# First key projection and decay/beta inputs made from raw activations, row factors applied to their results

### What does this kernel compute?

```python
def rmsnorm(x, w):
    xf = x.astype(jnp.float32)
    y = xf * lax.rsqrt(jnp.mean(xf * xf, axis=-1, keepdims=True) + EPS)
    return (y * w.astype(jnp.float32)).astype(x.dtype)
...
h = rmsnorm(x, norm_w)
proj = jnp.einsum('bsd,de->bse', h, w_in)
lru_x, lru_z, dn_qkv, dn_z, dn_b, dn_a = jnp.split(proj, SPLITS, axis=-1)
...
qkv = jax.nn.silu(causal_dwconv(dn_qkv, dn_conv_w)).astype(f32)
q, k, v = jnp.split(qkv, [DN_KEY_DIM, 2 * DN_KEY_DIM], axis=-1)
beta = jax.nn.sigmoid(dn_b.astype(f32))
g = -jnp.exp(dn_A_log.astype(f32)) * jax.nn.softplus(dn_a.astype(f32) + dn_dt_bias.astype(f32))
```

### What was edited?

Tiles of `x * norm_w`, without the row factor, are rounded and split as they land, and the first key projection and `ab` are made of them, tile by tile. The weights of that projection are loaded before the activations. Their results in PSUM are multiplied by the row factor afterwards (`key_scale`, `ab_scale`). The squares are no longer added in pairs: each of the 16 has a sum matmul of its own. The mean is turned into 4 columns for each half, the root and the reciprocal work on 128x4, and a diagonal matrix and a matmul against ones spread the factor over the partitions again, into PSUM, from where the normalising reads it. The normalised tiles are then made as before, over the raw ones, for everything that follows. The first query moves from before the second key projection to a third of the way into it, and the second key's low part from behind the first query's to before it.

```diff
-NORM_AHEAD = 5
+SUMS_BEFORE = {0: (0,), 1: (1,), 2: (2,), 3: (3,), 4: (4, 5), 5: (6,), 6: (7,),
+       8: (8, 9), 9: (10,), 10: (11, 12), 11: (13,), 12: (14, 15)}
+TURN_BEFORE = {7: 0, 13: 1}
+SPREAD_BEFORE = {9: 0, 15: 1}
...
 h32 = [work[2 + i // 2][:, HALF * (i % 2):HALF * (i % 2 + 1)] for i in range(4)]
-r_row = [work[4][:, HALF * f:HALF * (f + 1)] for f in range(2)]
+ms_row = [dg_blk1[:, HALF * f:HALF * (f + 1)] for f in range(2)]
+r_row = ms_row
+r_diag = [dg_inv1[:, HALF * f:HALF * (f + 1)] for f in range(2)]
+root_col = [small[:, 5, 4 * f:4 * f + 4] for f in range(2)]
+r_col = [small[:, 6, 4 * f:4 * f + 4] for f in range(2)]
 abT = keys[0:2 * NH, NH - 1, :]
...
 ss_ps = [pair2[:, HALF * f:HALF * (f + 1)] for f in range(2)]
+r_ps = ss_ps
+ms_col = [pair3[:, HALF + 4 * f:HALF + 4 * f + 4] for f in range(2)]
 ab_ps = [pp[1][0:2 * NH, HALF * f:HALF * (f + 1)] for f in range(2)]
...
-def pair_squares(eng, ops, f):
-    for i in range(PAIRS):
-        n = PAIRS * f + i
-        if n > 0:
-            eng.wait_ge(paired, n)
-        eng.wait_ge(squared, 2 * n + 2)
-        ops.tensor_tensor(squares[2 * i], squares[2 * i], squares[2 * i + 1], ALU.add) \
-            .then_inc(paired, 1)
 with nc.Block() as block:
...
         sp_eng.dma_start(par[:], t["par"]).then_inc(const_in, 16)
+        load(k_unit(0), t["w_k"][0])
+        sp_eng.dma_start(wab, t["wab"]).then_inc(wab_in, 16)
         for f in range(2):
...
                     .then_inc(x_in[4 * f + i], 16)
-            if f == 0:
-                load(k_unit(0), t["w_k"][0])
-                sp_eng.dma_start(wab, t["wab"]).then_inc(wab_in, 16)
         load(z_unit(0), t["w_z"][0])
...
         nc.gpsimd.tensor_tensor(wab_lo, wab, wab_hi.bitcast(F32), ALU.subtract).then_inc(wab_lo_done, 1)
-        low(k_unit(0))
-        pair_squares(pool, nc.gpsimd, 1)
         for n in range(2 * KT):
...
                 low(z_unit(2))
+            if h == 0:
+                low(k_unit(1))
             low(q_unit(h))
...
                 clear_lower(h - 2, q_unit(h))
-            low(k_unit(h + 1) if h + 1 < NH else x_unit(0))
+            if h > 0:
+                low(k_unit(h + 1) if h + 1 < NH else x_unit(0))
             if h >= 1:
...
+        def raw_high(n):
+            f, d = n // KT, n % KT
+            act.wait_ge(x_in[4 * f + d // 2], 16)
+            nc.scalar.activation(hT_hi[:, d, HALF * f:HALF * (f + 1)], x_raw[:, f, d, :], ACT.Copy,
+                                 scale=par[:, NORM_W + d:NORM_W + d + 1]).then_inc(raw_hi, 1)
         def square(n):
             f, d = n // KT, n % KT
-            act.wait_ge(x_in[4 * f + d // 2], 16)
-            if n >= KT and n % 2 == 0:
-                act.wait_ge(ss_part, (n - KT) // 2 + 1)
-            elif n >= KT:
-                act.wait_ge(paired, (n - KT) // 2 + 1)
+            if n >= KT:
+                act.wait_ge(ss_part, n - KT + 1)
             nc.scalar.activation(squares[n % KT], x_raw[:, f, d, :], ACT.Square).then_inc(squared, 1)
...
         def row_root(f):
-            act.wait_ge(mean_done, f + 1)
-            nc.scalar.activation(r_row[f], r_row[f], ACT.Sqrt).then_inc(root_done, 1)
+            act.wait_ge(ms_turned, f + 1)
+            nc.scalar.activation(root_col[f], ms_col[f], ACT.Sqrt).then_inc(root_done, 1)
...
             act.wait_ge(h_ready, n + 1)
+            act.wait_ge(raw_used, n + 1)
             nc.scalar.activation(hT_hi[:, d, HALF * f:HALF * (f + 1)], h32[n % 4], ACT.Copy) \
...
         def key_tap(h):
+            if h == 0:
+                act.wait_ge(k_scaled, 2)
             first_tap(conv_k(h), k_unit(h), keys[:, h, :], pp[h % 2][:], dn_col(TAPS - 1, K_J, h))
...
-        for n in range(KT):
-            square(n)
+        act.wait_ge(const_in, 32)
+        nc.scalar.activation(small[:, 7, 4:5], consts[:, 0:1], ACT.Sqrt)
+        high(k_unit(0))
         act.wait_ge(wab_in, 16)
         nc.scalar.activation(wab_hi, wab, ACT.Copy).then_inc(wab_hi_done, 1)
-        high(k_unit(0))
-        row_root(0)
-        for n in range(KT, 2 * KT):
+        for n in range(2 * KT):
+            raw_high(n)
+            if n == KT + 1:
+                row_root(0)
             square(n)
-        for n in range(2 * KT):
-            if n == NORM_AHEAD:
+            if n >= KT + 4:
+                h_high(n - KT - 4)
+        high(z_unit(0))
+        for n in range(4, 2 * KT):
+            if n == 6:
                 row_root(1)
-            if n == KT:
-                high(z_unit(0))
             h_high(n)
+            if n == KT + 4:
+                high(k_unit(1))
         for h in range(NH):
...
             if h == 0:
-                high(k_unit(1))
+                key_tap(0)
             if h == 1:
...
                 high(k_unit(h + 1) if h + 1 < NH else x_unit(0))
-            key_tap(h)
+                key_tap(h)
             if h == 0:
...
     def _(dve):
+        def raw_low(n):
+            f, d = n // KT, n % KT
+            cols = slice(HALF * f, HALF * (f + 1))
+            dve.wait_ge(raw_hi, n + 1)
+            nc.vector.scalar_tensor_tensor(out=hT_lo[:, d, cols], in0=x_raw[:, f, d, :],
+                                           scalar=par[:, NORM_W + d:NORM_W + d + 1],
+                                           in1=hT_hi[:, d, cols].bitcast(F32), op0=ALU.mult,
+                                           op1=ALU.subtract).then_inc(raw_lo, 1)
+        def row_mean(f):
+            dve.wait_ge(ss_part, KT * (f + 1))
+            nc.vector.tensor_scalar(ms_row[f], ss_ps[f], 1.0 / D, EPS, ALU.mult, ALU.add).then_inc(mean_done, 1)
         def row_scale(f):
-            dve.wait_ge(ss_part, PAIRS * (f + 1))
-            nc.vector.tensor_scalar(r_row[f], ss_ps[f], 1.0 / D, EPS, ALU.mult, ALU.add).then_inc(mean_done, 1)
             dve.wait_ge(root_done, f + 1)
-            nc.vector.reciprocal(r_row[f], r_row[f]).then_inc(r_done, 1)
+            nc.vector.reciprocal(r_col[f], root_col[f]).then_inc(r_done, 1)
+            dve.wait_ge(r_done, f + 1)
+            nc.vector.tensor_tensor(r_diag[f].rearrange("p (c i) -> p c i", i=C),
+                                    ident.unsqueeze(1).to_broadcast([P, 4, C]),
+                                    r_col[f].unsqueeze(2).to_broadcast([P, 4, C]), ALU.mult) \
+                .then_inc(r_diag_done, 1)
...
             if d == 0:
-                dve.wait_ge(r_done, f + 1)
-                dve.wait_ge(const_in, 32)
+                dve.wait_ge(r_spread, f + 1)
             if n >= 4:
...
             nc.vector.scalar_tensor_tensor(out=h32[n % 4], in0=x_raw[:, f, d, :],
-                                           scalar=par[:, NORM_W + d:NORM_W + d + 1], in1=r_row[f],
+                                           scalar=par[:, NORM_W + d:NORM_W + d + 1], in1=r_ps[f],
                                            op0=ALU.mult, op1=ALU.mult).then_inc(h_ready, 1)
...
+        def row_keep(f):
+            dve.wait_ge(r_spread, f + 1)
+            nc.vector.tensor_copy(r_row[f], r_ps[f]).then_inc(r_kept, 1)
+        def ab_scale():
+            for f in range(2):
+                dve.wait_ge(raw_used, KT * (f + 1))
+                dve.wait_ge(r_kept, f + 1)
+                nc.vector.tensor_tensor(abT[:, HALF * f:HALF * (f + 1)], ab_ps[f], r_row[f][0:2 * NH, :],
+                                        ALU.mult).then_inc(ab_copied, 1)
+        def key_scale():
+            dve.wait_ge(projected[k_unit(0)[0]], k_unit(0)[1] + 1)
+            for f in range(2):
+                cols = slice(HALF * f, HALF * (f + 1))
+                nc.vector.tensor_tensor(pp[0][:, cols], pp[0][:, cols], r_row[f], ALU.mult) \
+                    .then_inc(k_scaled, 1)
         def gate_inputs():
...
                 .then_inc(gate_dve, 1)
-            for f in range(2):
-                dve.wait_ge(ab_done, f + 1)
-                nc.vector.tensor_copy(abT[:, HALF * f:HALF * (f + 1)], ab_ps[f]).then_inc(ab_copied, 1)
             dve.wait_ge(ab_turned, 1)
...
-        pair_squares(dve, nc.vector, 0)
+        low(k_unit(0))
+        dve.wait_ge(const_in, 32)
+        for n in range(KT):
+            raw_low(n)
+        row_mean(0)
+        raw_low(KT)
         row_scale(0)
-        for n in range(2 * KT):
-            if n == NORM_AHEAD:
-                row_scale(1)
+        raw_low(KT + 1)
+        raw_low(KT + 2)
+        for n in range(4):
+            h_tile(n)
+            raw_low(KT + 3 + n)
+        raw_low(KT + 7)
+        h_tile(4)
+        row_mean(1)
+        h_tile(5)
+        row_scale(1)
+        for n in range(6, 2 * KT):
+            if n == KT:
+                row_keep(0)
+                low(z_unit(0))
             h_tile(n)
...
             h_low(2 * KT - 1)
-        low(z_unit(0))
+        row_keep(1)
+        ab_scale()
+        key_scale()
+        key_taps(0)
         gate_inputs()
...
             inverse_rows(h)
-            key_taps(h)
+            if h > 0:
+                key_taps(h)
         for l in range(NH + 1):
...
```

(72 more changed lines are left out.)

### What does the profiler show before the change?

One profiled execution on the slowest core, in us unless ns is written; L12 is line 12 of the kernel. 1 busy time (PEld: TensorE's weight loads), 2 busy tenths in 40 slices (PEclk: granted clock), 3 DMA queues, 4 the chain that ended last, 5 costly groups with the idle time before them and its releaser, 6 DMA issues.

```text
span 611.1 us, 8703 instructions; the slowest of 8 cores (603.9 to 611.1 us)
## 1 busy us (share of the span) xinstructions
PE 544.7 (89%) x3270; PEld 419.1 (69%) x3270; DVE 402.2 (66%) x696; ACT 339.8 (56%) x536; POOL 269.2 (44%) x217
## 2 busy tenths in 40 slices
PE   3569999999999989999999888998999999999772
PEld 1235778888887866666666667777877878777551
DVE  1797578877798996787777856454646554553323
ACT  3633466664566444777777683455545455554531
POOL 0765342444244559996788815162303111331340
PEclk9669999999999989999999998899999999995895
DMA  8502336544565312231211010325112320132200
GB/s 206 191 0 70 103 107 180 172 125 117 164 178 141 96 45 77 78 112 43 59 43 53 2 41 1 85 79 144 45 42 53 110 51 2 41 138 70 69 2 34
DMA packets 38457, 51.49 MB, mean 84 GB/s; under 512 B 25552, under 2 KB 27024, under 8 KB 38416
## 3 DMA queue, kind: packets, MB, share of 16 engines
q1 hardware_dynamic: 38416, 50.94, 28.9%
HBM read 47.22 MB, written 3.70 MB: 83 GB/s over the span
## 4 chain that ended last, share of the span: by engine, by line
PE 57%; DVE 14%; ACT 11%; POOL 6%; issue 5%; DMA 5%; SPq 2%; ACTq 0%; DVEq 0%; POOLq 0%
PE pp L1443 18%; PE pp L1465 9%; POOL w_lo L578 5%; PE pair L1662 4%; PE pair L1545 4%; PE pair L1481 4%; PE pair L1773 3%; DVE work L1009 3%; PE pp L1591 3%; PE pair L1789 3%; ACT w_hi L671 3%; PE pair L1794 2%; DMA keys<-in_wab 2%; DMA w_raw<-in_w_q 2%; DVE work L1091 2%
## 5 line engine op out<-in xcount | busy, mean ns | idle before, releaser
L578 POOL TENSOR_TENSOR w_lo<-w_raw,w_hi 128x1024 fp32r<-128x1024 f32 x33 | 79.1, 2396 | 167.1 <-ACT w_hi L671 166.9
L1443 PE MATMUL pp<-hT_hi,w_hi 128*128 128x512 f32 x256 | 105.6, 413 | 7.4 <-DVE hT_lo L1017 3.5
L1443 PE MATMUL pp<-hT_hi,w_lo 128*128 128x512 f32 x256 | 101.1, 395 | 0.0
L1443 PE MATMUL pp<-hT_lo,w_hi 128*128 128x512 f32 x256 | 100.5, 393 | 0.0
L578 POOL TENSOR_TENSOR w_lo<-work,w_hi 128x1024 fp32r<-128x1024 f32 x16 | 38.2, 2386 | 95.8 <-ACT w_hi L671 95.8
L856 ACT ACTIVATE work<-pair 128x128 f32<-128x128 f32 x64 | 17.8, 278 | 100.5 <-PE pair L1789 100.4
L1443 PEld LDWEIGHTS pp<-hT_hi,w_hi 128*128 128x128 f32 x256 | 48.6, 190 | 26.2 <-issue 6.9
L671 ACT ACTIVATE w_hi<-w_raw 128x1024 fp32r<-128x1024 f32 x41 | 43.2, 1054 | 28.5 <-PE pp L1443 14.4
L1465 PE MATMUL pp<-hT_hi,w_hi 128*128 128x512 f32 x128 | 55.9, 436 | 2.3 <-DVE work L1073 1.6
L1443 PEld LDWEIGHTS pp<-hT_lo,w_hi 128*128 128x128 f32 x256 | 48.6, 190 | 10.8 <-issue 1.7
L1465 PE MATMUL pp<-hT_hi,w_lo 128*128 128x512 f32 x128 | 55.6, 434 | 0.0
(11 more groups left out here) (228 smaller groups left out, 1323.8 us busy)
## 6 DMA issues: line engine op xcount, KB each, us to landing
work<-in_w_o SPq DMA_DIRECT2D x11, 512.0 KB, 4.0
grams<-in_xT SPq DMA_DIRECT2D x8, 512.0 KB, 12.7
w_raw<-in_w_k SPq DMA_DIRECT2D x8, 512.0 KB, 3.8
w_raw<-in_w_z SPq DMA_DIRECT2D x8, 512.0 KB, 4.7
work<-in_w_z SPq DMA_DIRECT2D x8, 512.0 KB, 3.6
work<-gc_rows SPq DMA_DIRECT2D x8, 512.0 KB, 6.4
w_raw<-in_w_x SPq DMA_DIRECT2D x8, 512.0 KB, 3.8
w_raw<-in_w_v SPq DMA_DIRECT2D x8, 512.0 KB, 4.1
```

Of the source, the lines that this page charges most:

```text
L578: nc.gpsimd.tensor_tensor(w_lo[buf][:], w_raw[RAWS[unit][0]][:], w_hi[buf][:].bitcast(F32), ALU.subtract).then_inc(lo_split[buf], 1)
L1443: mm = nc.tensor.matmul(dst[:, cols], w[buf][:, d * P:(d + 1) * P], h[:, d, cols], start=(r == 0), stop=(r == PASSES * KT - 1))
```

### What were the times without the change?

| | us |
|---|---|
| median of 3 runs | 616.09 (611.86 to 618.7) |
| the profiled execution's own time | 612.98 |
| its span, slowest core | 611.1 |
| PE busy | 544.7 (89%) |
| DVE busy | 402.2 (66%) |
| ACT busy | 339.8 (56%) |
| POOL busy | 269.2 (44%) |
| PE busy in the slices of about 15 us, from the start, in tenths | 3 5 6 9 |
| reciprocal of one half's factors, 128x512 on DVE | 3.35 |
| low part of a weight block, 128x1024 on POOL | 2.4 |

### Faster or slower?

Slower: a run takes 1.9% more time than it did.

The changed kernel takes 626.72 us (624.19 to 627.08) against 614.85 (611.86 to 618.7): the ratio is 1.0192, with a 95% interval from 1.0157 to 1.0228. It is slower by 1.9%, nearly 12 us. Executions in which the cores of one die ran at a lower clock are left out of all ratios.

The account below looks back on a forecast made before the run. The prediction took TensorE to be held before the second key projection by the preparation of activations. Earlier projection start -1.6, first query +2.9 and clock +2 made +3.3 us, less about 1 for VectorE: +2, so 618 us, range 609 to 626.

Parts of the forecast that it names:

- the hole in TensorE's work: Before the second key projection: TensorE held by the preparation of activations, at granted clock 0.50 from 40 to 45 us.
- The start and length of the raw stage: First key projection on raw tiles: start about 11 us, 22.3 us of matmuls, 16 of row sums, end near 53 to 55.
- The late factors: Second half's row factors arrive near 52 us, its 8 normalised tiles end about 63, second key projection starts near 66.
- The clock: At the second key projection: some 8 us of TensorE idling lower its clock again, costing about 2 us.
- The sum: Change in total time: -1.6 + 2.9 + 2 = +3.3 us, less about 1 us for VectorE, giving +2 us.
- 2.9 us for the query: First query, still to be done when the second key projection starts: +2.9 us (2.87 measured).
- an earlier start of the second key projection: Second key projection starts near 66 us instead of 67.6: -1.6 us.
- 1 for VectorE: When decay ends, VectorE already has its first key taps behind it: about 1 us less.
- The strongest other way: Normalising from PSUM avoids GpSimd, 0.7 us a tile; second key projection at 60 us, 608 us; faster by over 1%: chance 0.21.

Follow-up runs that it names:

- the run with the factors early: Changed kernel with row sums, turns and spreads earlier in TensorE's queue and ScalarE rounding no normalised tile before the last square: 620.1 us, ratio 1.0105.

### Why was the prediction wrong?

I forecast 618 us, with a range from 609 to 626, from an analysis of how the hole in TensorE's work would move. It took 626.7.

**The main cause of the measured outcome.** The second of the gate parts (TensorE's matmuls on one block of the gate's weight) ends 9.2 us later (71.9 to 81.1 us), and 14 to 15 us after it, in either kernel, come the first scores. In the kernel before TensorE's own matmuls fill that stretch; in the changed one there are 16 fewer, and it is as long, because the weights of the third gate part and of the second query must be rounded, split and multiplied one after another in the same buffer. It ends later for two reasons. The normalised tiles are late (their last low part at 64.4 us instead of 55.3), since the second half's row factors wait in TensorE's queue behind raw tiles; so TensorE idles for 10 of the 13 us behind the raw stage, and the second key projection starts no earlier than before (66.8 and 66.6 us) although the first query is still to be done. And the new order puts the first query and a second third of the second key projection between the start of that projection and the second gate part. Bringing the sums, turns and spreads forward in the queues, with no other work, took the ratio to before from 1.0192 to 1.0105; putting the old order back took it to 1.0112; both together gave 1.0023, with an interval that holds 1.

**The start and length of the raw stage: right, with two misses that cancelled.** I said that TensorE would start at 11 us and end near 53 to 55. Its first row sum began at 11.3 us and the last matmul of the first key projection ended at 53.2. The row sums took 0.86 us each instead of 1.0, 2.2 us less for all 16. But the first tile with the row sums on either side of it took 6.2 us, where 3.1 were enough later.

**The late factors: right in the moments, in part by luck.** I put the second half's factors near 52 us, the last normalised tile near 63 and the second key projection at 66. They were at 52.5, 64.4 and 66.8 us. I had priced the normalising at 1.0 to 1.5 us a tile; it took 0.7. The low parts that follow it filled the time instead: GpSimd was busy for 11.5 of the 13 us from 54 to 67.

**The clock: right for the first drop, and a second one not foreseen.** I allowed 2 us for a lower clock after the idle stretch. The granted clock of the slowest core was 0.51 of full from 67 to 72 us, and 16 matmuls took 6.11 us where 3.85 was measured for 16 at the full clock, 2.3 us more; in the median of the eight cores it was 1.7 us. The Trainium skill, "TensorE: Matmul & The Clock Gate", section "HAM oscillation — how this bites in real kernels", says that idle gaps make the array restart at the lower clock; the trace agrees, with PE busy for 3.06 of the 13 us ahead of it. The second drop came after TensorE had waited twice for 1.8 us between 83 and 91 us, and cost the second query 1.4 us (4.3 us, against 2.9 in the kernel with the old order put back, where neither wait nor drop was there).

**The sum: the step that failed.** I added 2.9 us for the query and 2 for the clock, took off 1.6 for an earlier start of the second key projection and 1 for VectorE, and called the total +2. Three terms were wrong.

- The second third of the key projection that now stands ahead of the second gate part, 3.85 us, was missing, and so were 0.6 us for the turn of the decay inputs. The sum had no term for them and gave no reason. Leaving the third out would be right if TensorE's amount of work set the pace, as it does that third earlier and not again. But behind the second gate part the rounding, splitting and multiplying in one buffer set it: 16 matmuls fewer stood there, 3.6 us of work, and TensorE waited 1.8 + 1.8 us in their place. From the projection's start to the second gate part's end the kernel before needed 5.3 us and the changed one 14.3: 2.9 for the query, 3.85 for the third, 0.6 for the turn and 1.7 for the clock make 9.05, against a difference of 9.0 in the medians of the cores.
- The projection started 0.2 us later instead of 1.6 earlier.
- The 1 us that VectorE's earlier key taps were to give back was 0.5 at most: from the second gate part to the first scores it took 14.4 us before and 13.9 in the changed kernel with the old order put back. In the changed kernel itself it took 15.3, since the second query ran at the lower clock.

So 9.0 + 0.2 + 0.9 us make the 10.1 by which the first scores were late, where I had summed to 2.

**My first theory after the result was wrong in the same place.** It took the first query's end as the deciding moment. With the query ahead of the projection it ended 4.6 us earlier and the time did not change, since the whole two thirds of the projection then stood ahead of the second gate part. When one third was moved behind the second gate part as well, 0.8% came back.

**The strongest other way, a faster kernel at 608 us: right for VectorE, not for the kernel.** I had said that normalising, with factors in PSUM, would pass at 0.7 us beside GpSimd and the second key projection start at 60 us. It did take 0.74 us. But GpSimd's low parts, at 1.43 us each for two of three tiles, still took their time: from the factors to the last low part it was 12 us. With the 4-column form alone, in the old order and on normalised tiles only, the projection started at 60.6 us and the kernel took 608.3 us against 613.2. That both figures are those of my other way is luck: it had the raw projection in it, and a gain of 8 us, not 4.9. So the form gained 0.94%, and by division the raw projection with its order cost 1.0192/0.9906, or 2.9%.

**What stays open.** With both edits the raw projection is even with the kernel before, but 1.2% (1.0023/0.9906) behind the 4-column form alone, its last low part 10.6 us later. That raw tiles keep TensorE and the memory of the high parts until 52 us, so that no normalised tile can replace its raw one before, would explain this, but is only argued; no run took it away alone. In the run with the factors early ScalarE's order was changed together with TensorE's, and no run separates the two.

### What carries over to other kernels?

Filling an engine's early idle time with work moved forward gains only if the work that everything else needs is not queued behind it: here the row factors waited behind matmuls for one head, and the idle time came back one stage later, 10 of 13 us. Place in an engine's queue first what others wait for (sums, turn, spread), and fill with the rest. And before a term is dropped because the same work is done anyway, look for the ladder that sets the stage's length, such as a single weight buffer that is rounded, split and used in turn: whatever is put ahead of its next rung counts in full, and the engine waits where the work stood before. Such waits can cost twice, as here the granted clock fell behind them.

### What did the runs show of the hardware?

- A granted clock of 1.00 in a window can mean that there is no entry for it. Three projection matmuls took 1.28 us at 13.3 us and 0.70 us from 17.5 us on, and the clock entries of this core begin at 17.3 us. 1.28/3 is 0.43 us a matmul, the spacing seen at a granted clock of 0.51 from 67 to 72 us; that the first tiles ran at the lower clock follows from the pace and is in no entry.
- VectorE's three-operand operation on 128x512 took 1389 ns on average with all tensor operands in SBUF and GpSimd at work, and 742 ns with one of them in PSUM and GpSimd at work too. In the kernel before, two of them with all tensor operands in SBUF took 1.31 us together from 37.45 us on, while GpSimd was idle (the line below), so the price is that of the neighbour at work. GpSimd's subtraction of the same size went from 1731 to 1458 ns. The Trainium skill, "GPSIMD Engine Reference", section "2. Architecture", says that GpSimd's SBUF ports are shared with VectorE; the trace agrees that the two slow each other, and shows that with one operand moved to PSUM nearly all of it is gone for that operation.

```profile
37.45 1.31 DVE L1009 SCALAR_TENSOR_TENSOR work<-grams,par,work 128x512 f32<-128x512 f32 x2
```

- VectorE's reciprocal took 3354 ns for 128x512 and 178 ns for 128x4, while a multiplication of 128x512 took 0.69 us. Going through four columns and back costs a turn (0.95 us), a root (0.17), the reciprocal, the diagonal (0.69) and a spread (0.86 on TensorE), but holds VectorE for 0.87 us instead of 3.35.
